# Part of the next stage's first tile multiplied from x and y apart, before the scale is known

### Which function is being tuned?

```python
def _rms_norm(x, g):
    xf = x.astype(jnp.float32)
    y = xf * lax.rsqrt(jnp.mean(xf * xf, axis=-1, keepdims=True) + EPS)
    return (y * g.astype(jnp.float32)).astype(x.dtype)
...
    h = _rms_norm(x, P['ffn1_norm_pre'][l])
    x = x + 0.5 * _rms_norm(_swiglu(h, P['ffn1_w_up'][l], P['ffn1_w_down'][l]), P['ffn1_norm_post'][l])
    h = _rms_norm(x, P['mix_norm_pre'][l])
    m, k_rows, v_rows, s_gla, s_ret = _mixer(h, l, P, past_k, past_v, s_gla0, s_ret0)
    x = x + _rms_norm(m, P['mix_norm_post'][l])
    h = _rms_norm(x, P['ffn2_norm_pre'][l])
    x = x + 0.5 * _rms_norm(_swiglu(h, P['ffn2_w_up'][l], P['ffn2_w_down'][l]), P['ffn2_norm_post'][l])
```

### What does the change do?

Of the first column tile of each stage (but the very first), the products of k 0 to 2 are made at the border, from the old x and from the unscaled y apart: 9 matmuls with x into bank 0, and 9 with y into bank 4. The opening leaves those three k of tile 0 out. Later VectorE multiplies bank 4 by the scale, and adds both when the tile is evicted. Of the six matmuls that nobody reads one is left. The high and low parts of x and y that this needs (6 on ScalarE, 6 on VectorE at each border) are made while the last tiles of the stage before are multiplied.

```diff
+            def over_border(l, u0, ly, m):
+
+                b = ly * 3 + m
+                ahead_part(l, u0, b, 0, 0, 1)
+                spread(ly, m)
+                ahead_part(l, u0, b, 0, 1, AHEAD)
+                ahead_part(l, u0, b, 1, 0, AHEAD)
+                keep_busy(1)
...
+            def ahead_part(l, u0, b, part, k0, k1):
+
+                if k0 == 0:
+                    pe.wait_ge(w_lo, l * UNITS + u0 + 1)
+                bank, at = (0, KD - AHEAD) if part == 0 else (4, KD - 2 * AHEAD)
+                for k in range(k0, k1):
+                    pe.wait_ge(ahead_lo, (2 * b + part) * AHEAD + k + 1)
+                    mm = product(ps[:, bank, 0:T], slot(l, u0), k, xn_h[:, at + k, :], xn_l[:, at + k, :], k == 0,
+                                 part == 1 and k == AHEAD - 1)
...
-                    opening_step(l, u0, n, i)
+                    opening_step(l, u0, n, i, done=AHEAD if l * 3 + m else 0)
...
-                    spread(l, norm // 2)
-                    keep_busy(6)
+                    over_border(*((l, U_MIX) if norm == 0 else (l + 1, U_F1)), l, norm // 2)
...
                 for t in range(2):
                     hi(act, l, d0 + 3 * m + t + 5)
+                following = None if last else (l, 2) if f == 0 else (l + 1, 0)
+                evicted = l * GROUPS + (G_F1 if f == 0 else G_F2) + KF + AHEAD
+                if following:
+                    ahead_his(*following, 0, evicted)
                 y_tile(l, m, None, phase, 2, 0, norm + 1, SLOTS + l * UNITS + d0 + 3 * m + 3)
                 for t in range(3):
                     hi(act, l, d0 + 3 * m + t + 7)
+                if following:
+                    ahead_his(*following, 1, evicted)
                 act.preload_act_table(ACT.Sqrt)
                 y_tile(l, m + 1, None, phase, 3, 1, norm + 1, SLOTS + l * UNITS + d0 + 3 * m + 6)
...
+            def ahead_los(l, norm, part, b, evicted):
+
+                if part:
+                    dve.wait_ge(evac, evicted)
+                for k in range(AHEAD):
+                    src, at = (y, KD - 2 * AHEAD + k) if part else (x, KD - AHEAD + k)
+                    dve.wait_ge(ahead_hi, (2 * b + part) * AHEAD + k + 1)
+                    dve.scalar_tensor_tensor(xn_l[:, at, :], src[:, k, :], gains[l][:, norm, k:k + 1], xn_h[:, at, :],
+                                             ALU.mult, ALU.subtract).then_inc(ahead_lo, 1)
+
+            def ahead_scale(b):
+
+                dve.tensor_copy(sq[1][:, :], ps_rs[:, 0:T])
+                dve.drain()
+                dve.wait_ge(ahead_used, b + 1)
+                dve.tensor_tensor(sq[1][:, :], sq[1][:, :], ps[:, 4, 0:T], ALU.mult).then_inc(ahead_scaled, 1)
+
+            def ahead_add(rows):
+
+                dve.drain()
+                dve.tensor_tensor(sq[1][0:rows, :], sq[1][0:rows, :], ps[0:rows, 0, 0:T], ALU.add)
+                dve.drain()
...
                     if v == N_OUT - 2:
                         lo(dve, l, U_F2 + 3)
+                    if v in (N_OUT - 3, N_OUT - 2):
+                        ahead_los(l, 4, v - (N_OUT - 3), l * 3 + 1, l * GROUPS + G_OUT + AHEAD)
                 root_y(l, 1)
```

More of the change, by code:

```diff
@@ L62 @@
 OPENING = 4
+AHEAD = 3
 PIECES = 8
@@ L388, in build @@
         x_new = sem("x_new")
+        ahead_hi, ahead_lo = sem("parts_of_x_and_y_high"), sem("parts_of_x_and_y_low")
+        ahead_used, ahead_scaled = sem("parts_multiplied"), sem("part_of_y_scaled")
         y_norm = sem("y_norm")
@@ L644, in tile_part, with opening_step @@
                     mm.then_inc(w_used, 1)
-            def opening_step(l, u0, n, i, order=range(KD), xh=xn_h, xl=xn_l):
+            def ahead_part(l, u0, b, part, k0, k1):
[6 more added lines that the diff above has]
+                                 part == 1 and k == AHEAD - 1)
+                if part == 1 and k1 == AHEAD:
+                    mm.then_inc(ahead_used, 1)
+            def over_border(l, u0, ly, m):
[5 more added lines that the diff above has]
+                keep_busy(1)
+            def opening_step(l, u0, n, i, order=range(KD), xh=xn_h, xl=xn_l, done=0):
                 pe.wait_ge(xn_lo, (l * 4 + n) * KD + i + 1)
                 for t in range(OPENING):
+                    if t == 0 and i < done:
+                        continue
                     if i == 0:
@@ L705, in ffn @@
                 opening(l, u0, n, m)
+                if l * 3 + m:
+                    pe.wait_ge(ahead_scaled, l * 3 + m)
                 up_pair(0, 2, False)
@@ L970, in _ @@
                 opening(l, U_MIX, 1, 1)
+                pe.wait_ge(ahead_scaled, l * 3 + 1)
                 pe.wait_ge(tables_loaded, PIECES * 16)
@@ L988, in _ @@
                 stat_y(l, 1)
-                spread(l, 1)
-                keep_busy(6)
+                over_border(l, U_F2, l, 1)
                 ffn(l, U_F2, G_F2, 4, 3, 2)
@@ L1040, in pre @@
                     act.wait_ge(x_new, (l * 3 + m) * KD + k + 1)
+                    if l * 3 + m and k == KD - 2 * AHEAD:
+                        act.wait_ge(ahead_used, l * 3 + m)
                     split_hi(l, n, k, x, norm)
@@ L1050, in pre, with ahead_his @@
                 root_x(l, m)
+            def ahead_his(l, norm, part, evicted):
+                if part:
+                    act.wait_ge(evac, evicted)
+                for k in range(AHEAD):
+                    src, at = (y, KD - 2 * AHEAD + k) if part else (x, KD - AHEAD + k)
+                    act.activation(xn_h[:, at, :], src[:, k, :], ACT.Copy, scale=gains[l][:, norm, k:k + 1]).then_inc(ahead_hi, 1)
             def y_tile(l, m, i, phase, bank, b, gain, used):
@@ L1237, in _ @@
                         hi(act, l, U_F2 + 3)
+                    if v in (N_OUT - 3, N_OUT - 2):
+                        ahead_his(l, 4, v - (N_OUT - 3), l * GROUPS + G_OUT + AHEAD)
                 root_y(l, 1, False)
@@ L1360, in begin @@
                 post(l, n, norm, update)
+                if update:
+                    ahead_scale(l * 3 + m - 1)
                 sum_x(l, m)
@@ L1376, in ffn @@
                 f, phase = norm // 4, norm // 2
+                opened = l * 3 + phase > 0
                 def up_step(i, q, ahead, late):
@@ L1380, in up_step @@
                     dve.wait_ge(w_used, 6 * i + (SLOTS + l * UNITS + u0 + 2 * q + 2))
-                    dve.tensor_tensor(gate[q][:, :], ps[:, 2 * q, 0:T], rs[:, :], ALU.mult).then_inc(up_mul, 1)
+                    first = opened and isinstance(v, int) and v == 0
+                    if first:
+                        ahead_add(P)
+                    dve.tensor_tensor(gate[q][:, :], sq[1][:, :] if first else ps[:, 2 * q, 0:T], rs[:, :], ALU.mult).then_inc(up_mul, 1)
                     dve.tensor_tensor(up[q][:, :], ps[:, 2 * q + 1, 0:T], rs[:, :], ALU.mult).then_inc(evac, 1)
@@ L1422, in ffn @@
                     lo(dve, l, d0 + 3 * m + t + 5)
+                following = None if l == DEPTH - 1 and f == 1 else (l, 2) if f == 0 else (l + 1, 0)
+                if following:
+                    ahead_los(*following, 0, l * 3 + phase, l * GROUPS + g0 + KF + AHEAD)
                 add_square(l, m, phase, 0)
@@ L1425, in ffn @@
                     lo(dve, l, d0 + 3 * m + t + 7)
+                if following:
+                    ahead_los(*following, 1, l * 3 + phase, l * GROUPS + g0 + KF + AHEAD)
                 if l == DEPTH - 1 and f == 1:
@@ L1614, in z_tile @@
                     if v == 0:
-                        dve.tensor_tensor(alr[0:RANK, :], src[0:RANK, :], rs[0:RANK, :], ALU.mult).then_inc(evac, 1)
+                        ahead_add(RANK)
+                        dve.tensor_tensor(alr[0:RANK, :], sq[1][0:RANK, :], rs[0:RANK, :], ALU.mult).then_inc(evac, 1)
                     elif scale is None:
```

### Where does the old version spend its time?

The page is one execution under the profiler, slowest core; times in us unless marked ns, Lnnn a source line. Parts: engine busy times, 40 slices in busy tenths (PEclk is TensorE's granted clock), DMA queues, the critical chain, the costliest instruction groups (busy, mean ns, idle before and its releaser), DMA issues.

```text
span 1363.2 us, 24696 instructions
## 1 busy us (share of the span) xinstructions
PE 1331.2 (98%) x9613; PEld 1292.3 (95%) x9613; DVE 819.3 (60%) x1230; ACT 637.1 (47%) x1001; POOL 130.7 (10%) x131
## 2 busy tenths in 40 slices
PE   5999999999999999999999999999999999999998
PEld 5999999988889999999999999999888899999998
DVE  5755544687666855554485555448866678555542
ACT  5544433653456644434464443346435565444433
POOL 2000000361000300000030000004600020000000
PEclk9999999999999999999999999999999999999999
DMA  7555555543344455544544554455333345544552
GB/s 185 171 164 171 164 164 148 155 120 86 91 119 122 124 146 147 154 143 142 162 123 144 150 153 140 146 161 148 91 86 91 101 124 155 154 146 147 146 151 66
DMA packets 351753, 187.49 MB, mean 138 GB/s; under 512 B 6320, under 2 KB 348604, under 8 KB 351688
## 3 DMA queue, kind: packets, MB, share of 16 engines
q1 hardware_dynamic: 348368, 177.49, 45.8%
q0 software_dynamic: 2480, 8.10, 1.7%
q10 hardware_dynamic: 840, 0.99, 0.3%
HBM read 182.24 MB, written 4.33 MB: 137 GB/s over the span
## 4 chain that ended last, share of the span: by engine, by line
PE 92%; DVE 4%; DMA 1%; ACT 1%; issue 1%; DVEq 1%; ACTq 0%; POOL 0%; SPq 0%; POOLq 0%
PE ps L634 28%; PE ps L636 28%; PE ps L635 28%; DVE w_l L513 1%; DMA raw<-in_ffn_w_up_dram 1%; PE ps L930 1%; PE ps L829 1%; PE ps L804 1%; PE ps L943 1%; DMA par_in<-in_ret_norm_dram 0%; PE ps L902 0%; DVE probs L1478 0%; PE ps L687 0%; DVE z L1537 0%; DVE y L1320 0%
## 5 line engine op out<-in xcount | busy, mean ns | idle before, releaser
L634 PE MATMUL ps<-xn_l,w_h 128*128 128x320 f32 x1840 | 579.4, 315 | 4.0 <-DVE xn_l L1309 3.6
L636 PE MATMUL ps<-xn_h,w_h 128*128 128x320 f32 x1840 | 567.9, 309 | 0.0
L635 PE MATMUL ps<-xn_h,w_l 128*128 128x320 f32 x1840 | 567.8, 309 | 0.0
L513 DVE TENSOR_TENSOR w_l<-raw,w_h 128x1024 fp32r<-128x1024 f32 (+1 forms) x340 | 410.7, 1211 | 168.3 <-ACT w_h L504 168.1
L504 ACT ACTIVATE w_h<-raw 128x1024 fp32r<-128x1024 f32 (+1 forms) x342 | 353.4, 1035 | 235.2 <-DMA raw<-in_ffn_w_down_dram 129.1
L634 PEld LDWEIGHTS ps<-xn_l,w_h 128*128 128x128 f32 x1840 | 345.1, 188 | 14.6 <-DVE xn_l L1309 5.4
L635 PEld LDWEIGHTS ps<-xn_h,w_l 128*128 128x128 f32 x1840 | 345.3, 188 | 1.5
L636 PEld LDWEIGHTS ps<-xn_h,w_h 128*128 128x128 f32 x1840 | 345.1, 188 | 0.0
L634 PE MATMUL ps<-hid_l,w_h 128*128 128x320 f32 x704 | 217.3, 309 | 0.0
L635 PE MATMUL ps<-hid_h,w_l 128*128 128x320 f32 x704 | 217.3, 309 | 0.0
L636 PE MATMUL ps<-hid_h,w_h 128*128 128x320 f32 x704 | 217.3, 309 | 0.0
(11 more groups left out here) (242 smaller groups left out, 1118.3 us busy)
## 6 DMA issues: line engine op xcount, KB each, us to landing
raw<-in_ffn_w_up_dram SPq DMA_DIRECT2D x176, 512.0 KB, 3.8
raw<-in_ffn_w_down_dram SPq DMA_DIRECT2D x64, 448.0 KB, 3.8
raw<-in_w_in_dram SPq DMA_DIRECT2D x54, 512.0 KB, 3.8
raw<-in_ffn_w_down_dram SPq DMA_DIRECT2D x32, 512.0 KB, 4.0
raw<-in_w_out_dram SPq DMA_DIRECT2D x16, 512.0 KB, 4.0
const<-in_tables_dram POOLq DMA_DIRECT2D x8, 298.0 KB, 4.6
x_in<-in_x_prompt_dram SPq DMA_DIRECT2D x1, 1024.0 KB, 6.3
scores<-in_cache_diff_k_dram POOLq DMA_DIRECT2D x2, 512.0 KB, 5.4
```

The costliest lines, as they stand in the source:

```text
L513: dve.tensor_tensor(w_l[s][:, 0:cols], raw[s][:, 0:cols], w_h[s][:, 0:cols], ALU.subtract).then_inc(w_lo, 1)
L634: pe.matmul(out, w_h[s][:, w], xl, start=first, stop=False)
L635: pe.matmul(out, w_l[s][:, w], xh, start=False, stop=False)
L636: return pe.matmul(out, w_h[s][:, w], xh, start=False, stop=last)
```

### How long did it take before?

| what | us |
| --- | --- |
| time, median of 3 runs (1365.51 to 1367.72) | 1365.83 |
| the profiled execution: its own time / its span | 1364.96 / 1363.2 |
| TensorE busy (matmul) | 1331.2 (98%) |
| VectorE busy / ScalarE busy | 819.3 (60%) / 637.1 (47%) |
| TensorE's waits for the first split of the new x, 5 borders | 3.6 |
| TensorE's waits for the reciprocal, 5 borders | 2.4 |
| the 30 matmuls that nobody reads (60 records), 5 borders | 14.5 |
| three matmuls following one another in the opening start at | 257.94, 258.08, 258.23 |
| one split of x alone: high (ScalarE) / low (VectorE) | 0.56 / 0.77 |
| last reciprocal at the border around 1113 us starts at | 1113.04 |

### Did it help?

Change in run time: +0.64%.

The changed kernel takes 1374.34 us (median of 6 runs, 1372.15 to 1377.85) against 1366.02 us before (6 runs, 1365.18 to 1367.72): 1.0064 times as long, 95% interval 1.0054 to 1.0074. It is slower by 8.3 us. The profiled execution has a span of 1372.7 us against 1363.2.

What follows compares the result with a forecast made beforehand. TensorE was taken to bound the kernel at 98% of the span, a serial chain the five borders; 1.35 or 3.6 us later, plus 1 us clock, less 0.8 us a border summed to 12.3 us, taken as 10: 1376 us, range 1370 to 1383.

Steps and rivals of the forecast that it cites:

- ScalarE after a feed-forward stage: Three borders: three new copies of y, about 0.45 us each, ahead of table load and last square, make it 1.35 us later.
- VectorE after the mixer: Two borders: six new low parts at about 0.73 us around the last two sums bring the reciprocal 3.6 us later.
- What comes back in the opening: Nine matmuls fewer save 1.3 us; TensorE then reaches tile 0's last k 0.5 us early, leaving some 0.8 us a border.
- Filler for filler: At the five borders TensorE only fills in during the serial chain; swapping filler for real products shortens nothing there.
- The clock: TensorE idles longer at the borders, which slows the spread after; put at 1 us a border.
- The sum: Three borders at 1.55 us and two at 3.8 us make 12.3 us of loss; 10 us was taken.
- the guess: Some of the clock's loss may hide under the wait for the first split, so 10 us instead of 12.3 us.
- The rival: Copies and low parts fit into waits for weights, squares no later: 1361 us; faster by over 0.2% was given 0.07.

### Why was the prediction right?

**The main cause.** The new copies were put in front of the last square, where ScalarE and VectorE had no time left; their place costs what the change loses. With the same copies made earlier, while ScalarE waits for weight transfers, and nothing else altered, the kernel took 1364.5 us instead of 1374.34, against 1366.41 us before.

**ScalarE after a feed-forward stage: right.** The step was: the last weight piece comes late, three copies of 0.45 us and the table load of 1.28 us follow it, so the square and the reciprocal come 1.35 us late. Measured at the three borders: 1.38, 1.30 and 1.33 us. In the timeline the copies take 1.45 us together and the load 1.28 us. The Trainium skill, page "ScalarE: Activation LUTs", section "What ACT_TABLE_LOAD costs", gives 1283 ns for a load, and for a copy with a scale read by pointer 186 + 93 + 0.833 ns an element, less 93 ns of overlap back to back; an estimate by that page is 1.45 us for three copies of 320 elements. The trace agrees with both. The section adds a drain of about 1380 ns to each switch of tables; here the square starts right behind the load (253.88 against 252.59 + 1.28), so for this switch the measured 1.28 us is the whole cost.

**VectorE after the mixer: late as forecast, but by less and by another engine.** The step was: six low parts at 0.73 us delay the reciprocal by 3.6 us (six of them are 4.4 us; what takes off the 0.8 us was not said). It came 2.48 and 2.52 us later, and VectorE stood idle before it (0.76 and 0.15 us): what ends the chain is ScalarE's last square, which had to wait for the copies of x, a weight piece and the copies of y. At the first of the two borders 0.6 us of the delay are the lower clock's: from the last square to the reciprocal it was 2.17 us, where it is 1.56 us at the full clock. The price of a low part was read where GpSimd adds a tile to x at the same time. Two low parts of the kernel before, the second beside such an addition, the first without one but for its last 0.15 us:

```profile
22.86 0.55 DVE L1309 SCALAR_TENSOR_TENSOR xn_l<-x,par,xn_h 128x320 fp32r<-128x320 f32 x1 [0.26 <-ACT xn_h L1022]
...
256.42 7.40 POOL L521 TENSOR_TENSOR x<-x,y 128x320 f32<-128x320 f32 x7 [1.05 <-DVE y L1320]
...
257.95 0.77 DVE L1309 SCALAR_TENSOR_TENSOR xn_l<-x,par,xn_h 128x320 fp32r<-128x320 f32 x1
```

In all seven profiles the low parts beside GpSimd's additions have a median of 0.77 us, and those with no addition beside them take 0.53 to 0.56 us, alone or in a row. The new ones stand where GpSimd adds nothing, and three of them take 1.47 us, 0.49 us each.

**What comes back in the opening: right.** The step was: nine matmuls less are 1.3 us, but TensorE then waits 0.5 us for the split of the last k, which leaves 0.8 us. From the reciprocal on, the first border is 0.73 us shorter, with a wait of 0.33 us for that split. With the copies out of the way, the three feed-forward borders ended up 0.72, 0.70 and 0.64 us shorter than before. With the copies alone, without the saved products, the kernel took 1379.51 us, 5.2 us more than the change; 3.7 us of this are the 0.7 us a border, and the rest goes with a clock that fell at two more borders.

**Filler for filler: right.** The step was that real products in place of idle matmuls shorten nothing by themselves, as the chain decides when the first split is there. The first split's distance from the reciprocal at the first border is 3.96 us before and after.

**The clock: about right in sum, not in place.** The step was 1 us for each border, 5 us. Measured are stretches at half the clock at the second, third and fifth border and none at the first and fourth, and one inside the first mixer, 2.0 us, that no step named. At the three borders they cost 1.9, 0.7 and 0.6 us, of which the last border had 0.9 us before; with the first mixer that is 4.3 us more than before. That a longer idle time of TensorE brings the lower clock at each border is not what happened: two borders had waits of 1.34 and 1.31 us and kept the full clock. With TensorE's wait filled by idle matmuls the kernel took 1371.75 us, 2.6 us less by the medians, which is not clear of noise; in the profile one border kept the full clock by it and was 1.9 us shorter from the last square on, and the third did not. Only the two levels appear in the rows (1.00 and 0.50 or 0.51 in a stretch that lies wholly within one). By the Trainium skill, page "TensorE: Matmul & The Clock Gate", section "What's actually happening", the gate passes either half or all of the pulses, set by how busy the engine has been. The trace agrees on the two levels.

**The sum.** The terms gave 12.3 us: 11.3 us of later reciprocals, 5 us of clock, 4.0 us back. The profile shows 9.5 us: 8.4 us of later reciprocals without the clock's part, 4.3 us of clock, 3.7 us back, and 0.5 us before the first border and behind the last. The medians show 8.3 us. So the forecast of 12.3 us was high by the delay after the mixer, 3.6 us twice against 1.9 and 2.5 us. I took 10 us on the guess that a part of the clock's loss is hidden; what brought the time near 1376 us was mostly the smaller delay after the mixer, and that this and the guess are of about one size was luck.

**The rival** was that the copies fit into the engines' waits for weights, with 1361 us. They do fit when placed there, and then the kernel is at 1364.5 us; 1361 us were not reached, because after the mixer the reciprocal stays 0.9 and 0.3 us late and the mixers lose 2.0 and 1.5 us at the lower clock.

**Open.** Why the clock falls in the first mixer in every profile with the copies (five profiles of four kernels, 1.3 to 2.0 us) and in neither of the kernel before; what of the change brings it was not separated. Also open is why a wait is followed by the lower clock at one border and not at another.

### What carries over to other kernels?

Work that prepares the next stage is free only if it stands where its engine waits for something that comes later anyway; the same instructions cost nothing ahead of a late weight piece and 1.35 us a border right behind it. So look, on each side engine, at the last instruction that the serial chain needs and at the wait just before it, and put new work ahead of that wait. And take the price of a short instruction from a place with the same company: a low part cost 0.77 us beside GpSimd's additions and 0.55 us without them, and in a row 0.49 us.

### What did the hardware show beyond expectation?

- The same low part on VectorE takes 0.55 us where GpSimd adds nothing and 0.77 us (median) beside its additions, in all seven profiles; whether the additions are the cause was not separated by a run. VectorE's scaling of y, which reads one input from PSUM, takes 0.48 us in both cases. Three copies in a row on ScalarE take 1.45 us, while one alone takes 0.55 us.
- The length of TensorE's wait does not by itself say whether the lower clock follows. In the change it followed at the third border (690.4 us) after waits of 1.39 and 1.50 us in the two profiles, and not at the first and fourth, with 1.34 and 1.31 us, then 1.13 and 1.20 us. With the copies alone it followed at the first and fourth, after 1.24 and 1.22 us, and not at the third, after 1.38 us.
- Three idle matmuls in TensorE's waits (two ahead of the sums, one ahead of the last square) went with the full clock at the first mixer border; two at the third border did not keep it, and the spread still took 1.63 us.
- Six idle matmuls take 2.76 us at the full clock and 4.80 us where it had just fallen; there they hold the opening up by 1.45 us.
